# Where 1/rms of x is computed: GpSimd with a power of -0.5, or ScalarE with ln and exp, in a hybrid decoder block

**Profile.** How to read it: one execution, slowest core, us unless ns; L and a number is a source line. 1 busy time by engine, 2 the same in 40 slices (tenths; PEclk the granted TensorE clock), 3 DMA queues, 4 the chain that set the end, 5 groups by cost and what they waited for, 6 DMA issues and landing times.

```text
span 734.5 us, 11338 instructions; the slowest of 8 cores (728.5 to 734.5 us)
## 1 busy us (share of the span) xinstructions
PE 709.7 (97%) x3807; PEld 328.6 (45%) x3881; DVE 293.8 (40%) x487; ACT 235.2 (32%) x483; POOL 151.1 (21%) x248
## 2 busy tenths in 40 slices
PE   7989899999999999999999999999999999999996
PEld 4434344444444544444444444444444444444442
DVE  4347553489886872211211254432211221113332
ACT  5645533565446652111111143212111111112111
POOL 4765474001003322222221100000111111000000
PEclk9999999999999999999999999999999999999999
DMA  8966676156236999887765653213555655301111
GB/s 211 222 155 155 147 138 142 48 94 102 44 43 115 202 170 191 120 122 115 106 110 72 85 104 82 81 58 81 79 78 73 83 73 76 58 1 58 58 58 58
DMA packets 44826, 74.68 MB, mean 102 GB/s; under 512 B 12625, under 2 KB 20945, under 8 KB 44770
## 3 DMA queue, kind: packets, MB, share of 16 engines
q0 software_dynamic: 21600, 44.57, 39.5%
q1 hardware_dynamic: 23170, 29.38, 15.0%
HBM read 97.48 MB, written 10.53 MB: 147 GB/s over the span
## 4 chain that ended last, share of the span: by engine, by line
PE 85%; DMA 5%; issue 3%; DVE 3%; ACT 3%; SPq 1%; DVEq 0%; POOL 0%; ACTq 0%; POOLq 0%
PE bank L402 55%; PE bank L635 21%; PE bank L591 6%; DMA sb_y<-x 3%; PE bank L478 3%; DMA sb_w_out<-w_in 2%; ACT sb_zb L663 1%; DMA sb_g4mem<-gd 1%; PE bank L409 1%; ACT L669 1%; DVE sb_xnT L864 1%; SPq L360 0%; DVE sb_sq L964 0%; ACT sb_sq L703 0%; DVE sb_xn L854 0%
## 5 line engine op out<-in xcount | busy, mean ns | idle before, releaser
L402 PE MATMUL bank<-sb_xn2T,sb_wr 128*128 128x512 bf16 x1380 | 302.8, 379 | 1.5
L402 PEld LDWEIGHTS bank<-sb_xn2T,sb_wr 128*128 128x128 bf16 x1408 | 137.6, 98 | 166.3
L1067 DVE TENSOR_TENSOR sb_actb<-bank,sb_sring 128x512 bf16<-128x512 f32 x88 | 60.9, 692 | 238.2 <-PE bank L402 236.8
L635 PE MATMUL bank<-sb_w_down,sb_actb 128*128 128x512 bf16 x690 | 151.5, 380 | 0.7
L821 ACT ACTIVATE sb_sring<-bank 128x512 f32<-128x512 f32 x88 | 52.5, 597 | 243.2 <-PE bank L402 243.1
L635 PEld LDWEIGHTS bank<-sb_w_down,sb_actb 128*128 128x128 bf16 x704 | 68.8, 98 | 83.1
L402 PE MATMUL bank<-sb_xnT,sb_wr 128*128 128x512 bf16 (+1 forms) x437 | 85.1, 349 | 0.7 <-issue 0.2
L228 POOL DMA_DIRECT2D sb_wr<-w_gate x44 | 23.2, 528 | 273.6 <-PE bank L402 273.6
L402 PE MATMUL bank<-sb_xnT,sb_w_out 128*128 128x512 bf16 x241 | 58.4, 387 | 4.2 <-DVE sb_xnT L864 2.0
L402 PEld LDWEIGHTS bank<-sb_xnT,sb_wr 128*128 128x128 bf16 x448 | 38.6, 97 | 46.5 <-issue 3.1
L591 PE MATMUL bank<-sb_w_out,sb_y 128*128 128x512 bf16 x250 | 56.6, 379 | 1.7 <-DVE sb_h L1038 1.4
(11 more groups left out here) (98 smaller groups left out, 472.1 us busy)
## 6 DMA issues: line engine op xcount, KB each, us to landing
sb_wr<-w_gate POOLq DMA_DIRECT2D x44, 256.0 KB, 3.8
sb_wr<-w_up POOLq DMA_DIRECT2D x44, 256.0 KB, 4.8
sb_y<-x SPq DMA_DIRECT2D x16, 512.0 KB, 7.9
sb_h<-x POOLq DMA_DIRECT2D x16, 512.0 KB, 7.5
out<-sb_h SPq DMA_DIRECT2D x15, 512.0 KB, 2.6
sb_g4mem<-gd SPq DMA_DIRECT2D x48, 135.0 KB, 4.3
sb_w_down<-w_down POOLq DMA_DIRECT2D x22, 256.0 KB, 7.1
sb_wr<-w_in POOLq DMA_DIRECT2D x12, 256.0 KB, 5.9
```

The lines of the kernel that those rows point to most:

```text
L402: mm = pe.matmul(bank[:, 0:ncol], w[:, k, :], src[:, k, col0:col0 + ncol], start=(k == 0), stop=(k == KD - 1))
L635: mm = pe.matmul(banks[bank_d(g) + dh][:, :], actb[:, f, j * 128:(j + 1) * 128], w_down[:, f, dh * 512:(dh + 1) * 512], start=(f == 0), st ...
L1067: dve.tensor_tensor(out=actb[:, f, t2 * 512:(t2 + 1) * 512], in0=bank_u(n)[:, :], in1=sring[n % 2][:, :], op=ALU.mult).then_inc(s_act, 1)
```

**Timings so far.**

| what | value |
|---|---|
| median of 3 runs | 737.12 us (734.6 to 737.12) |
| the profiled execution | 736.08 us; span of its slowest core 734.5 us |
| busy: TensorE / VectorE / ScalarE / GpSimd | 97% / 40% / 32% / 21% |
| chain of waits that ended last, by engine | PE 85%, DMA 5%, DVE 3%, ACT 3%, issue 3%, POOL 0% |
| 0 to 140 us: ScalarE table loads at lines 669, 690, 686 | 3, 2 and 2, of 1.283 us each |
| ln and exp of 128x4 | 0.2 us each |
| GpSimd copy of 128x31 (L285) | 12, mean 0.275 us |
| granted clock of the cores | 0.992 (core 6, the slowest) to 0.999 |

**Task.**

```python
# D_MODEL 1024, SEQ 2048, 16 meta tokens ahead of x, W_A = W_B = 512, D_FF 2816
def rms_norm(x, g):
    xf = x.astype(jnp.float32)
    y = xf * lax.rsqrt(jnp.mean(xf * xf, axis=-1, keepdims=True) + RMS_EPS)
    return (y * g.astype(jnp.float32)).astype(x.dtype)

def mixer(xn, ...):
    h = jnp.einsum("btd,de->bte", xn, w_in)
    b_gate, c_gate, h_a, glu_val, glu_gate = jnp.split(h, ...)
    y_a = b_gate * causal_depthwise_conv(c_gate * h_a, conv_a_w)      # 3 taps
    g = glu_val * jax.nn.sigmoid(glu_gate)
    z = causal_depthwise_conv(g, conv_b_w) + conv_b_bias              # 31 taps
    y_b = jax.nn.silu(layer_norm(z, ln_b_gain, ln_b_bias))
    return jnp.einsum("bte,ed->btd", jnp.concatenate([y_a, y_b], -1), w_out)

mix = mixer(rms_norm(h, pre_mix_norm), ...)       # h = [meta tokens, x]
h = h + rms_norm(mix, post_mix_norm)
ff = swiglu(rms_norm(h, pre_ffn_norm), w_gate, w_up, w_down)
return (h + rms_norm(ff, post_ffn_norm))[:, N_META:, :]
```

**Patch.** For groups 2 to 4, the ln and exp leave ScalarE's program. GpSimd takes the mean square plus epsilon with one `tensor_scalar` (128x4) and raises it to the power -0.5 with one `tensor_tensor` (128x4) against four columns that a memset at the start set to -0.5. In GpSimd's program the pair for group t stands right behind `copy_g(X_AT[t])`, in the fourth group ahead of the next weight chunk's load. The meta tokens and the first group stay on ScalarE.

```diff
+    X_HALF = 260
...
+        pool.memset(stats[:, X_HALF:X_HALF + 4], -0.5).then_inc(s_half, 1)
...
+        def x_rs(t):
+            sums, cols = 4 * t + 5, slice(4 * t, 4 * t + 4)
+            ss, ln, rs = stats[:, X_SS:X_SS + 16], stats[:, X_LN:X_LN + 16], stats[:, X_RS:X_RS + 16]
+            pool.wait_ge(s_xsq, sums)
+            pool.wait_ge(s_half, 1)
+            pool.tensor_scalar(out=ln[:, cols], in0=ss[:, cols], scalar1=1.0 / D, scalar2=EPS_RMS, op0=ALU.mult,
+                               op1=ALU.add).then_inc(s_xms, 1)
+            pool.wait_ge(s_xms, t)
+            pool.tensor_tensor(out=rs[:, cols], in0=ln[:, cols], in1=stats[:, X_HALF:X_HALF + 4],
+                               op=ALU.pow).then_inc(s_xrs, 1)
+
         for m in range(8):
             copy_g(m)
+            for t in (1, 2):
+                if m == X_AT[t]:
+                    x_rs(t)
         for n in range(C_F + NWR):
             if n < NWR:
                 pool.wait_ge(s_bg, 8 + n + 1)
             load_chunk(n)
             if n < NWR:
                 copy_g(8 + n)
+                if 8 + n == X_AT[3]:
+                    x_rs(3)
...
                 if m == X_AT[t] + 1:
                     x_sq(4 * t + 3)
                     x_sq(4 * t + 4)
-                    x_rs(4 + t, 4 * t + 5, 4 * t, 4, 128)
```

More of the change, by code:

```diff
@@ L153, in build_nc @@
     s_ident, s_ones, s_zero = sem("s_ident"), sem("s_ones"), sem("s_zero")
-    s_fill = sem("s_fill")
+    s_fill, s_half, s_xms = sem("s_fill"), sem("s_half"), sem("s_xms")
     s_mask, s_w4, s_row = sem("s_mask"), sem("s_w4"), sem("s_row")
```

**Estimate beforehand.** The prediction took TensorE, busy 97% of the span, as the bound. Second group +4.2, third 0, fourth -1.1 and clock +0.4 gave +3.5 us, so 740.6 us, 8 in 10 between 737.3 and 744.5.

**Effect.** Slower: a run takes 0.58% more time than it did.

With the change the kernel takes 740.51 us (median of 8 runs, 738.90 to 742.74); the kernel before took 737.12 us beside it (8 runs, 734.60 to 739.06). The ratio is 1.0058 with a 95% interval of 1.0042 to 1.0074: slower, by about half a per cent, and clear of zero. Some executions, of any kernel, have the cores of one die at a lower granted clock and take some per cent longer; the medians and ratios in this document leave them out. The mean span of the eight cores in the profiled executions rose from 732.5 to 736.6 us.

What follows compares the result with a forecast made beforehand.

Steps and rivals of the forecast that it cites:

- within 0.5%: Whole kernel: the time stays within 0.5% of the kernel before; chance 0.47.
- slower: Whole kernel: it becomes slower than the kernel before; chance 0.47, against 0.06 for faster.
- the fourth group's gain: Fourth group: 1/rms comes near 83.4 us, not 84.5; of TensorE's 1.40 us wait about 1.1 goes, sum -1.1 us.
- the clock's term: After TensorE's longer gaps: a lower granted clock can reach every core, costing another 0 to 2 us; 0.4 put in.
- the price of one operation: Second group's 1/rms on GpSimd: two small operations, each nearer 0.3 us than 1, give it at about 37.9 us.
- the place in GpSimd's order: Second group: GpSimd is inside copy_g(1) when VectorE started before; 1/rms comes at about 37.9 us, not 33.3.
- Size of the second group's delay: Second group: VectorE's work moves by 4.5 us, less about 0.4; TensorE's second transposes about 4.2 later; sum +4.2 us.
- that last copy: Last copy of copy_g(1) on GpSimd, ahead of the second group's pair: starts near 37 us, when g's write has landed.
- Third group: Third group: GpSimd is free at 55.1 us, the sums at 54.6, and TensorE did not wait; sum 0.
- ScalarE's table loads are worth nothing here: ScalarE's 1.28 us table loads go away, but it is 32% busy, so only when 1/rms is ready counts.

Runs made afterwards that it cites:

- the first of the two filling kernels: The changed kernel with six 128x512 matmuls on constant data, results unread, ahead of the second group's transposes: 741.14 us, ratio 1.0067 to the kernel before.

**Why the prediction was right, and which steps of it missed.**

The forecast was 740.6 us, slower by 3.5, with even chances for "within 0.5%" and "slower"; the kernel took 740.5 us, 0.58% more than before. The kernel became slower because the second group's 1/rms now waits for GpSimd to pass another job in its program order, so that VectorE and TensorE start on the group some 4 us later. That is the cause that the forecast named; the fourth group's gain, the sign of the clock's term and the price of one operation were wrong.

**Main cause: the place in GpSimd's order. Right, and shown.** GpSimd ran its program in order in every trace, and the second group's two operations stand behind copy_g(1), the copies that GpSimd makes of the unit's GLU output. These in turn stand behind a wait for a write to memory, on the slowest core issued at 26.5 us and landed by 34. VectorE's first product of that group moved from 34.5 to 38.8 us in the mean of the eight cores, and TensorE waited 2.4 to 4.2 us for it where before at most one core waited, 0.4 us. With the two operations moved up in GpSimd's program, ahead of that wait, the kernel took 737.1 us, 1.0016 times the kernel before (0.9997 to 1.0035), with every power still on GpSimd. With no power anywhere and only VectorE made to wait for the end of copy_g(1), the kernel before became slower, 1.0032 times (1.0015 to 1.0048).

**Size of the second group's delay: forecast +4.2 us, measured +3.9.** The first full projection behind the group's transposes starts at 44.7 us in the mean before, and at 48.5 after. GpSimd's four copies of copy_g(1) did shrink, as forecast, from 4.54 us or more before to 2.92 on every core; VectorE idled beside them. The Trainium skill, "GPSIMD Engine Reference", section "Specifications", says that GpSimd shares its SBUF interfaces with VectorE and contends with VectorE instructions that read two SBUF inputs; the traces agree: four copies took 2.92 us alone and 4.54 to 5.52 beside VectorE's product of x and gain.

**Price of the two operations: partly mis-sized.** The forecast gave each "nearer 0.3 than 1" us. The multiply-add took 0.19 us, the power 1.01 to 1.05. From the start of GpSimd's last copy ahead of them to VectorE's first product it took 1.86 us, where the forecast had let 0.9 pass. In the sum this showed little: VectorE's first product came 4.3 us later in the mean, where 4.5 had been forecast. A second error hid it: the forecast let that last copy start 4.3 us behind the like copy of copy_g(0) (32.7 to near 37 us), when a write has landed, and it started 3.57 us behind on every core, with no wait for a write.

**Third group: forecast 0, and 0 it was.** TensorE's transposes of it waited for no product on any core, before or after, and it stood 3.5 us behind the kernel before at the first pair and at the second.

**Fourth group: forecast -1.1 us. Wrong: this gain did not come.** It was read from one core, the slowest, on which a late load of x had put off the sums until GpSimd was free. Counted from the start of the last sum's read-out, VectorE followed by 2.2 us on every core before; after, by 2.0 to 3.7, 3.0 in the mean, because on seven of eight cores the sums came first and then waited for GpSimd. On the slowest core of after the sums were there at 83.9 us and GpSimd at 85.3. On the one core where GpSimd was free in time, VectorE followed the sums by 1.97 us against 2.23 before: 0.3 us sooner and not 1.1, since a power of 1.05 us had taken the place of a table load of 1.28. In the mean of the cores, TensorE's delay against the kernel before was 3.5 us at the third group's transposes, and 3.3 and 3.5 us at the two pairs of the fourth's: nothing came back to stay. With the third and fourth group alone on GpSimd the kernel took 1.0012 times the time before (0.9990 to 1.0035), no gain.

**Clock: forecast a cost of 0 to 2 us, 0.4 put in. The drop came on every core, but where it cost nothing, and the term has the wrong sign.** The forecast let the longer waits bring to every core a drop of the granted clock as long as the one that the slowest core showed before. Over 38 to 54 us the granted clock is 0.79 to 0.89 on all eight cores after, and was 1.00 on six of them before. Windows of the slowest core after (stretch and its length in us; PE, PEld, DVE, ACT, POOL busy; granted clock as a share of full; DMA share; GB/s):

```profile
40.00:42.00 2.00, 0.61 (x8) 0.46 (x8) 2.00 (x2) 0.00 (x0) 0.00 (x0) 1.00 0.01 4
42.00:44.00 2.00, 1.66 (x16) 1.06 (x20) 2.00 (x5) 0.00 (x0) 0.85 (x1) 0.58 0.13 39
44.00:46.00 2.00, 2.00 (x24) 0.73 (x20) 2.00 (x3) 0.00 (x0) 1.87 (x2) 0.56 0.55 102
46.00:48.00 2.00, 1.43 (x24) 0.93 (x16) 1.74 (x4) 1.49 (x3) 1.49 (x4) 1.00 0.90 163
```

VectorE is busy for 7.74 of these 8 us and sets the pace. TensorE, at half its clock from some 42 to 46 us, still had to wait 0.57 us for VectorE's next copy. The second pair of transposes came 7.35 to 7.36 us behind VectorE's first product on all eight cores after, and again when sixteen matmuls on constant data, put ahead of the first transposes, had kept TensorE at full clock through the convolution, which then took 1.91 us and not 3.10. So this slow stretch cost nothing.

What a drop costs depends on the work that it falls on. The first full projection behind the second group, core 6 before and core 3 after:

```profile
44.06 4.98 PE L402 MATMUL bank<-sb_xnT,sb_w_out 128*128 128x512 bf16 x15 [1.38 <-DMA sb_g4mem<-gd]
```

```profile
49.21 3.61 PE L420 MATMUL bank<-sb_xnT,sb_w_out 128*128 128x512 bf16 x16 [1.05 <-DVE sb_xnT L881]
```

Before, the drop fell on this projection on two of eight cores, 5.1 and 5.0 us long; after, it was over by then on every core, and the projection took 3.4 to 3.6. TensorE's mean delay shrank from 3.9 us at the start of this projection to 3.5 at the third group's transposes: the clock gave back 0.4 us where the forecast charged 0.4. The sixteen matmuls show the other side. They moved the drop onto this projection on seven of eight cores, 5.0 to 6.5 us long, and the kernel took 1.0070 times the time before (1.0054 to 1.0085), no better than the changed kernel's 1.0058.

**ScalarE's table loads are worth nothing here. Right.** ScalarE lost 8.2 us of work in the change, and no time was won. The Trainium skill, "ScalarE: Activation LUTs", section "Table sets: the hidden batching unit", says that ln and exp share a table set; the trace agrees, with one load of 1.28 us ahead of the ln of each of the three groups before, and none between ln and exp.

The terms that failed nearly cancel. Forecast were 4.2 for the second group, -1.1 for the fourth and 0.4 for the clock, 3.5 in all. Found were 3.9, about 0 and -0.4, and some 0.6 us more behind the fourth group's transposes: the mean span of the cores grew by 4.1 us, against a delay of 3.5 there, and no run isolated that rest. That the time was met to 0.1 us is luck to that extent; the runs of one kernel spread over some 4 us. Open stays also whether the third and fourth group on GpSimd cost a little, which the interval up to 1.0035 allows.

**What to carry to other kernels.**

Before work is moved to an idle engine, look at where that engine's program stands when the input is ready. A busy share of 21% says nothing of a wait on a DMA ahead of the spot: here 1.2 us of work let VectorE start 4.3 us later, and with the same work put ahead of that wait no loss could be told from zero. Before a lower granted clock is priced, look at what TensorE does in that stretch: beside a busy VectorE it was free, on a projection it took 1.4 us or more. And read a hoped-for gain on every core, not on the slowest one of one execution, whose late load may be its own.

**What the runs showed of the hardware.**

- GpSimd's power on 128x4 f32 takes 1.01 to 1.05 us, five times its multiply-add of the same shape (0.19 us); ScalarE's ln and exp took 0.2 us each, with 1.28 us of table load ahead of them.
- GpSimd's 128x31 copy took 0.21 us alone and 1.01 to 1.02 us beside VectorE's product of x and gain, a factor of five for a short instruction, where four longer copies took 1.6 to 1.9 times as long (4.54 to 5.52 us against 2.92).
- A stretch at half clock cost TensorE nothing while VectorE set the pace (the transposes came 7.35 to 7.36 us behind VectorE's first product, at either clock), and 1.4 to 2.9 us when it fell on a full projection of sixteen 128x512 matmuls (5.0 to 6.5 us against 3.6).
- Nine 128x512 fp32r matmuls on constant data took 4.21 us in a row at the start of the changed kernel, 0.47 us each; sixteen took 4.08 us ahead of the second group's transposes, 0.26 us each, at a granted clock of 1.00. The 0.56 us on which the six were planned was the mean duration of one at the start, and it is no price of a row: in the row of sixteen one took 0.39 us and the next began 0.25 us behind it. So the first of the two filling kernels was too short.
